# Pairing 128-slot and 64-slot expert passes chunk by chunk in a mixture-of-experts stage

## The chip, the cores and the metric

One NeuronCore of a Trainium2 chip runs the whole program. The metric is the device time in microseconds (us) of one execution, as the median of several runs.

## The reference

Two transformer blocks over 256 image tokens and 256 context tokens, width 1024, float32. Block 1 ends in a mixture of experts, and the change lies there alone:

```python
def moe_ffn(h, router, w1, w3, w2):
    shape = h.shape
    ht = h.reshape(-1, shape[-1])
    logits = (ht @ router).astype(jnp.float32)
    top_v, top_i = lax.top_k(logits, TOP_K)          # TOP_K = 2 of N_EXPERTS = 8
    wts = jax.nn.softmax(top_v, axis=-1)
    combine = jnp.sum(jax.nn.one_hot(top_i, N_EXPERTS, dtype=jnp.float32) * wts[..., None], axis=1).astype(h.dtype)
    ...
        return acc + cw[:, None] * swiglu(ht, e1, e3, e2), None    # swiglu: (silu(h @ w1) * (h @ w3)) @ w2
```

256 tokens choose 2 of 8 experts each. An expert's three matrices (1024 x 2816 twice, 2816 x 1024) are 33 units of 1 MB.

## The kernel before, in words

The experts are sorted by their number of tokens, and each gets a pass p = 0 to 7. A pass gathers its tokens into slots with a selection matrix, runs the expert, and scatters the result back. Passes 0 to 4 are full: 128 slots. Pass 1 (`WIDE`) takes 32 slots more on the side. Passes 5, 6 and 7 are narrow: 64 slots, for the three experts with the fewest tokens. Three more full passes stand behind a branch for experts with more tokens than slots; these inputs don't need them.

A pass has FC = 11 chunks c of 256 hidden columns. A chunk g = 11 p + c has three weight units: up 0, up 1 and down. TensorE's order is a software pipeline over all chunks of the run (`run_steps`): a step does the up product of chunk g, the turning (transposing) of the activations of chunk g-1, and the down product of chunk g-2.

A full chunk does float32 in three fast products, for which each weight unit is split first: `high` on ScalarE (ACT) copies `raw` to the rounded `w_hi`, and then `low` on VectorE (DVE) makes `w_lo = raw - w_hi`. A narrow chunk multiplies `raw` itself, in plain float32, so it has no split. SyncE loads the units into a ring of `RAW_RING` = 5 places; a place is free again when `low` has read it (full) or when TensorE has used it (narrow, wide). Split units have a ring of `W_RING` = 4 places.

All engines work in program order. In a full step, ACT and DVE put a split behind each unit that TensorE uses: behind unit s comes the split of unit s + `W_RING` (`split_behind`), so TensorE has up to three ready units ahead. `silu` (ACT) makes `e_sil` from a chunk's up product and `product` (DVE) makes `e_act`; after the turning, `columns_turned` copies it back as `eT_hi` (ACT) and `eT_lo` (DVE), for a narrow chunk as `eT_plain` (ACT alone). `gather` puts the next pass's tokens together in step c = 7, `half_high` and `half_low` copy them out as `xt_hi` and `xt_lo`. `output` copies a finished pass out in step c = 2; `scatter` on TensorE and `added` on DVE spread it over four steps.

Of the kernel before, what the change touches and what calls it, by code (L numbers as in the profile page):

```python
# [25 lines left out]
F32 = mybir.dt.float32  # L26
# [6 lines left out]
P = 128  # L33
# [10 lines left out]
EXPERTS = 8  # L44
# [260 lines left out]

def pass_units():

    out = []
    for passes in RUNS:
        for up, _, down in run_steps(passes):  # L310
            out += [("up", up, 0), ("up", up, 1)] if up is not None else []
            out += [("down", down)] if down is not None else []
    assert len(out) == PASSES_OF * EXPERT_UNITS
    return out
# [3 lines left out]
UNIT_AT = {key: m for m, key in enumerate(UNIT_LIST)}  # L318
RUN_END = tuple((passes[-1] + 1) * EXPERT_UNITS for passes in RUNS)


def run_last(r):
    return (RUNS[r][-1] + 1) * FC - 1
# [12 lines left out]
NARROW, SLOTS = range(5, EXPERTS), 64  # L336
HALF_GROUPS = P // SLOTS


def is_narrow(p):  # L340

    return p in NARROW
# [11 lines left out]

SPLIT_LIST = [m for m, key in enumerate(UNIT_LIST) if not is_narrow(unit_of_expert(key)[0])]
SPLIT_OF = {m: s for s, m in enumerate(SPLIT_LIST)}

# [6 lines left out]
def split_limit(r):  # L364

    return split_end(r) + (0 if is_narrow(RUNS[r][-1]) else W_RING - 1)


def split_behind(r, key):

    s = SPLIT_OF[UNIT_AT[key]] + W_RING
    return [s] if s < split_limit(r) else []
# [192 lines left out]
TURN_BANK, SCATTER_BANK = 2, 3  # L565
# [3 lines left out]
def build(nc, ctx, units, x_in, ctx_in, const_in, cols_in, wsm_in, gw2_in, lam_in, rope_in, out):  # L569
# [85 lines left out]
    picked = at("picked", A_GL + 2952, [P, 2, 3, EXPERTS])  # L655
    order, order_parts = at("order", A_AM + 320, [P, EXPERTS, EXPERTS]), at("order_parts", A_GL + 3888, [P, 3, EXPERTS, EXPERTS])
    xt_plain = at("xt_plain", A_ACTT, [P, 2, KT, P])
    selT_plain = at("selT_plain", A_GL + 1280, [P, 2, 2, P])
    eT_plain = at("eT_plain", A_GL + 1792, [P, 2, 256])
    ey_plain = at("ey_plain", A_OD, [P, 512])  # L660
# [13 lines left out]
    raw_more = [at(f"raw_more{i}", (A_V, A_GV)[i], [P, UNIT]) for i in range(2)]  # L674
    w_hi_more, w_lo_more = at("w_hi_more", A_X, [P, UNIT], F32R), at("w_lo_more", A_GG, [P, UNIT], F32R)
# [105 lines left out]
    hi_places = [w_hi[:, (first_w + i) % RING, :] for i in range(RING)] + [w_hi_more[:, :]]  # L781
    lo_places = [w_lo[:, (first_w + i) % RING, :] for i in range(RING)] + [w_lo_more[:, :]]
# [11 lines left out]
    def down_bank(p, h):  # L794

        return 4 + 2 * (p % 2) + h

    def up_bank(g):

        return 0 if g // FC == WIDE else (g + WIDE * FC) % 2  # L800

    def gather_bank(p, n):

        return SCATTER_BANK if p == WIDE + 1 else down_bank(p, n)
# [5 lines left out]
    def select_place(p):  # L810
        return sel if p < EXPERTS else sel_more[p - EXPERTS]
# [14 lines left out]
    def _(sp):  # L826
# [48 lines left out]
        load_more(RING + 1, lambda p: EXPERTS - p)  # L875
        ordered = {0: EXPERTS}
# [36 lines left out]
    def _(pool):  # L913
# [18 lines left out]
        def select_narrow(p):  # L932

            twice = const[:, C_IOTA:C_IOTA + SLOTS].unsqueeze(1).to_broadcast([P, HALF_GROUPS, SLOTS])
            for tt in range(2):
                pool.tensor_scalar(sel[:, tt, :].rearrange("p (j n) -> p j n", j=HALF_GROUPS), twice, route[:, tt, 4, p:p + 1],
# [12 lines left out]
        for p in range(1, EXPERTS):  # L949

            pool.wait_ge(esem("selT"), p)
# [15 lines left out]
    def _(act):  # L967
# [399 lines left out]
        def half_high(p, n):  # L1367
            act.wait_ge(esem("gathered"), 2 * p + n + 1)
            if is_narrow(p):
                act.activation(xt_plain[:, p % 2, 4 * n:4 * n + 4, 0:SLOTS],  # L1370
# [7 lines left out]
        def selection_turned(p):  # L1378
            act.wait_ge(esem("selT"), p + 1)
            if p >= 2:  # L1380
                act.wait_ge(esem("scattered"), 4 * (p - 1))
# [1716 lines left out]
```

## Time and profile before

| what | value |
|---|---|
| median of 3 runs | 1798.19 us (1795.9 to 1801.63) |
| the profiled execution's own time | 1800.37 us |
| its span | 1798.4 us |
| mean granted TensorE clock | 0.973 of full speed |
| TensorE matmul busy | 1694.8 us, 94% |
| DVE, ACT busy | 1015.4 us, 794.1 us |

The span is the time from the first to the last instruction of the profiled execution; the time of a run also has about 2 us around it. Busy times are sums over an engine's instructions, and they say nothing of what waited for what. Passes 0 to 7 lie between about 980 us and 1778 us of the span.

### The profile page before, as it was taken

Reading aid. Unit: us, or ns where it says so; the run is one execution under the profiler, and the core shown is the slowest. Engines: PE = TensorE matmul, PEld = TensorE weight load, DVE = VectorE, ACT = ScalarE, POOL = GpSimd, SP = SyncE. Lnnn points to the kernel's source line nnn. Section 1 sums busy time; section 2 is a strip of 40 time slices with the busy share of each in tenths; the row PEclk is TensorE's granted clock in tenths of the full one; section 3 lists DMA queues with packets and bytes.
Section 4 is the critical chain, followed back from the end, with each engine's and each line's share of the span. In section 5 each row is a group of like instructions: output and inputs, shape, how many; then the busy total and the mean of one; then the engine's idle time right before and its main releaser. Section 6 shows DMA issues by size and latency. Waiting matters only on the chain.

```text
span 1798.4 us, 25945 instructions
## 1 busy us (share of the span) xinstructions
PE 1694.8 (94%) x10337; PEld 1310.9 (73%) x10337; DVE 1015.4 (56%) x1403; ACT 794.1 (44%) x1225; POOL 55.0 (3%) x40
## 2 busy tenths in 40 slices
PE   6999989999999999999887999999999998889886
PEld 4877668988888888887677887777788887444442
DVE  3335656677677434643766986667799895101012
ACT  4416545622212223725546765556677774100101
POOL 0000000000000000000000530000000000000000
PEclk8999989999999999999978999999999999999998
DMA  8412053244467422231024977668999897899997
GB/s 332 150 71 71 1 201 145 79 185 170 185 237 263 179 94 94 80 117 48 24 71 151 357 287 258 237 235 354 344 351 360 343 360 295 327 421 421 420 421 327
DMA packets 56830, 407.53 MB, mean 227 GB/s; under 512 B 6322, under 2 KB 6450, under 8 KB 7808
## 3 DMA queue, kind: packets, MB, share of 16 engines
q1 hardware_dynamic: 56128, 404.38, 58.6%
q8 instruction: 85, 1.39, 0.3%
q0 software_dynamic: 288, 0.79, 0.1%
q10 hardware_dynamic: 288, 0.63, 0.1%
q14 instruction: 41, 0.34, 0.1%
HBM read 404.73 MB, written 1.05 MB: 226 GB/s over the span
## 4 chain that ended last, share of the span: by engine, by line
PE 82%; DMA 7%; DVE 5%; ACT 4%; issue 2%; SPq 0%; POOL 0%; DVEq 0%; ACTq 0%
PE psum L2243 60%; PE psum L2850 4%; DMA raw_more<-units 4%; DMA raw<-units 4%; PE psum L2860 2%; PE psum L2748 2%; PE psum L2806 1%; PE psum L2876 1%; PE psum L2888 1%; PE psum L2442 1%; PE psum L2269 1%; DVE w_lo L1551 1%; PE psum L2466 1%; PE psum L2538 1%; PE psum L2260 1%
## 5 line engine op out<-in xcount | busy, mean ns | idle before, releaser
L1551 DVE TENSOR_TENSOR w_lo<-raw,w_hi 128x1024 fp32r<-128x1024 f32 x130 | 153.0, 1220 | 144.9 <-ACT w_hi L980 144.6
L2243 PE MATMUL psum<-act_hi,w_hi 128*128 128x512 f32 (+1 forms) x608 | 221.1, 364 | 2.1 <-DVE w_lo L1551 2.1
L2243 PE MATMUL psum<-act_hi,w_lo 128*128 128x512 f32 (+1 forms) x608 | 218.7, 360 | 0.0
L2243 PE MATMUL psum<-act_lo,w_hi 128*128 128x512 f32 (+1 forms) x608 | 218.7, 360 | 0.0
L980 ACT ACTIVATE w_hi<-raw 128x1024 fp32r<-128x1024 f32 x130 | 130.3, 1053 | 161.8 <-DMA raw<-units 87.5
L2018 DVE TENSOR_TENSOR w_lo<-raw,w_hi 128x2048 fp32r<-128x2048 f32 x75 | 171.5, 2289 | 41.7 <-ACT w_hi L1360 41.4
L1360 ACT ACTIVATE w_hi<-raw 128x2048 fp32r<-128x2048 f32 x75 | 143.8, 1918 | 68.4 <-PE psum L2243 43.2
L2018 DVE TENSOR_TENSOR w_lo<-raw_more,w_hi 128x2048 fp32r<-128x2048 f32 x49 | 112.1, 2289 | 46.2 <-ACT w_hi L1360 46.0
L2243 PE MATMUL psum<-w_hi,act_hi 128*128 128x256 f32 (+1 forms) x368 | 130.2, 354 | 3.4 <-DVE w_lo L1551 1.7
L2243 PE MATMUL psum<-w_hi,xt_hi 128*128 128x512 f32 x332 | 132.1, 398 | 0.0
L2243 PE MATMUL psum<-w_lo,xt_hi 128*128 128x512 f32 x332 | 129.9, 391 | 0.0
L2243 PE MATMUL psum<-w_hi,xt_lo 128*128 128x512 f32 x332 | 129.7, 391 | 0.0
L2067 DVE TENSOR_TENSOR e_act<-e_sil,psum 128x256 f32<-128x256 f32 (+1 forms) x88 | 32.2, 366 | 172.4 <-ACT e_sil L1434 172.4
L2243 PEld LDWEIGHTS psum<-act_hi,w_hi 128*128 128x128 f32 x608 | 115.5, 190 | 19.1 <-DVE w_lo L1551 2.7
L2243 PEld LDWEIGHTS psum<-act_hi,w_lo 128*128 128x128 f32 x608 | 115.3, 190 | 17.6
L2243 PEld LDWEIGHTS psum<-act_lo,w_hi 128*128 128x128 f32 x608 | 115.4, 190 | 16.5
L2243 PE MATMUL psum<-w_lo,act_hi 128*128 128x256 f32 (+1 forms) x368 | 123.1, 334 | 0.0
L2243 PE MATMUL psum<-w_hi,act_lo 128*128 128x256 f32 (+1 forms) x368 | 123.0, 334 | 0.0
L1360 ACT ACTIVATE w_hi<-raw_more 128x2048 fp32r<-128x2048 f32 x49 | 94.0, 1918 | 65.7 <-DMA raw_more<-units 35.0
L1434 ACT ACTIVATE e_sil<-psum 128x256 f32<-128x256 f32 (+1 forms) x88 | 29.4, 334 | 197.5 <-PE psum L2850 193.4
L1608 DVE SCALAR_TENSOR_TENSOR folded<-raw,c_cols,folded 128x512 f32<-128x512 f32 x140 | 101.5, 750 | 3.3
L2243 PEld LDWEIGHTS psum<-w_hi,act_hi 128*128 128x128 f32 x368 | 69.8, 190 | 26.0 <-issue 12.0
(363 smaller groups left out, 3249.3 us busy)
## 6 DMA issues: line engine op xcount, KB each, us to landing
raw<-units SPq DMA_DIRECT2D x275, 1024.0 KB, 5.1
raw_more<-units SPq DMA_DIRECT2D x107, 1024.0 KB, 6.7
X<-ctx_in SPq DMA_DIRECT2D x1, 1024.0 KB, 8.5
X<-x_in SPq DMA_DIRECT2D x1, 1024.0 KB, 10.6
out<-X SPq DMA_DIRECT2D x2, 512.0 KB, 2.8
const<-const_in ACTq DMA_DIRECT2D x1, 524.0 KB, 7.4
rope<-rope_in POOLq DMA_DIRECT2D x2, 256.0 KB, 4.9
wsm<-wsm_in SPq DMA_DIRECT2D x1, 384.0 KB, 7.0
```

The costliest lines, as they stand in the source:

```text
L980: act.activation(w_hi[:, w_slot(i), part], raw[:, i % RING, part], ACT.Copy).then_inc(hi_ready, 1)
L1360: act.activation(w_place(m)[0], raw_place(m), ACT.Copy).then_inc(esem("w_high"), 1)
L1434: act.activation(e_sil[:, g % 2, 0:n], psum[:, up_bank(g), 0:n], ACT.Silu).then_inc(esem("sil"), 1)
L1551: ins = dve.tensor_tensor(w_lo[:, w_slot(i), part], raw[:, i % RING, part], w_hi[:, w_slot(i), part].bitcast(F32), ALU.subtract)
L1608: ins = dve.scalar_tensor_tensor(total, part, share, total, ALU.mult, ALU.add)
L2018: dve.tensor_tensor(lo, raw_place(m), hi.bitcast(F32), ALU.subtract).then_inc(esem("w_ready"), 1)
L2067: dve.tensor_tensor(e_act[:, g % 2, 0:n], e_sil[:, g % 2, 0:n], psum[:, up_bank(g), n:2 * n], ALU.mult).then_inc(esem("act"), 1)
L2243: ins = pe.matmul(dst, lhs(a), rhs(b), start=first and n == 0, stop=last and n == 2)
L2260: ins = pe.matmul(bank(key)[group, 0:256], c_cols[:, k, :], raw[:, n % RING, k * 256:(k + 1) * 256], start=k < 4, stop=k >= 4)
L2748: ins = pe.matmul(psum[:, gather_bank(p, n), (k % 4) * slots:(k % 4 + 1) * slots], src[:, tt, k * P:(k + 1) * P], select_place(p)[:, tt, 0 ...
L2850: ins = pe.matmul(psum[SLOTS * j:SLOTS * (j + 1), up_bank(g), 0:2 * P].rearrange("p (g n) -> p g n", g=2), xt_plain[:, p % 2, k, 0:SLOTS], ...
L2860: ins = pe.matmul(psum[SLOTS * h:SLOTS * (h + 1), down_bank(p, 0), :], eT_plain[:, g % 2, SLOTS * j:SLOTS * (j + 1)], weight[:, j * D_MODE ...
```

## The change

The passes get another order: the experts by rank 0, 1, 2, 5, 3, 6, 4, 7 (`PLACE_OF_RANK`), so that passes 0, 1, 2, 4, 6 are full and passes 3, 5, 7 narrow. From pass 2 on, a step of TensorE holds a full chunk and the narrow chunk of the same c beside it: up full, up narrow, turn full, turn narrow, down full, down narrow. The units are loaded in that order. The narrow side has buffers and PSUM banks of its own. The ring of loaded units has 7 places, and that of split ones 3.

Before pass 2 a split still stands `W_RING` units behind a used unit. From pass 2 on it stands in the step of its own unit (`splits_at`). The gather of the next two passes is cut into pieces, one or two of them in each of steps c = 7 to 10 (`gather_pieces`). The scatters of both passes of a pair lie in steps c = 2 to 9 of the next pair. DVE has 8 more memsets in pass 0 (`place_wanted`).

```diff
-RAW_RING, W_RING = 5, 4
-def run_steps(passes):
-
-    g0, g1 = passes[0] * FC, (passes[-1] + 1) * FC
-    for g in range(g0, g1 + 2):
-        yield g if g < g1 else None, g - 1 if g0 <= g - 1 < g1 else None, g - 2 if g0 <= g - 2 else None
+PLACE_OF_RANK = (0, 1, 2, 5, 3, 6, 4, 7)
+RAW_RING, W_RING = 7, 3
+NARROW, SLOTS = (3, 5, 7), 64
+FIRST_PAIR = 2
+def run_steps(r):
+
+    rows = []
+    for p in RUNS[r]:
+        if not is_narrow(p):
+            beside = (p + 1,) if is_narrow(p + 1) else ()
+            rows += [tuple(q * FC + c for q in (p,) + beside) for c in range(FC)]
+    for i in range(len(rows) + 2):
+        yield tuple(rows[j] if 0 <= j < len(rows) else () for j in (i, i - 1, i - 2))
...
-def split_behind(r, key):
-
-    s = SPLIT_OF[UNIT_AT[key]] + W_RING
-    return [s] if s < split_limit(r) else []
+def splits_at(r, key):
+
+    s = SPLIT_OF[UNIT_AT[key]]
+    if r == 0 and s >= SINGLE_SPLITS:
+        return [s]
+    return [s + W_RING] if s + W_RING < (split_limit(r) if r else SINGLE_SPLITS) else []
...
+def gather_pieces(r, p, c):
+
+    if r or p == 0 or is_narrow(p) or not 0 <= c - GATHER_STEP < 4:
+        return []
+    a = p + 1 if p == WIDE else p + 2
+    pieces = [[(a, 0)], [(a, 1)], [(a, 2), (a + 1, 0)], [(a + 1, 1), (a + 1, 2)]][c - GATHER_STEP]
+    return [piece for piece in pieces if piece[0] <= EXPERTS]
```

ScalarE's program in a step (`run`, ACT; DVE's has the same shape):

```diff
+            for ups, turned, downs in run_steps(r):
+                full = [g for g in ups if not is_narrow(g // FC)]
+                for g in full:
+                    p, c = divmod(g, FC)
...
+                    if p >= FIRST_PAIR:
+                        for q in outputs_at(r, p, c):
+                            output(q)
+                    for s in splits_at(r, ("up", g, 0)):
+                        high(s)
...
+                    for s in splits_at(r, ("up", g, 1)):
+                        high(s)
+                    if p != WIDE:
+                        silu(g)
+                if len(ups) == 2:
+                    for g in downs[:1]:
+                        for s in splits_at(r, ("down", g)):
+                            high(s)
+                    silu(ups[1])
+                for g in turned:
+                    columns_turned(g)
...
+                for g in full:
+                    p, c = divmod(g, FC)
+                    for q, piece in gather_pieces(r, p, c):
+                        half_high(q, piece) if piece < 2 else selection_turned(q)
```

And on TensorE, the wait of a turning (`turn_chunk`), which in a step with two chunks is, for the narrow one, a wait for the full one just ahead of it:

```diff
-            pe.wait_ge(esem("act"), g + 1)
-            if g:
-                wait_turned_columns(g - 1)
+            pe.wait_ge(esem("act"), CHUNK_AT[g] + 1)
+            for h in CHUNKS[max(CHUNK_AT[g] - 2, 0):CHUNK_AT[g]]:
+                wait_turned_columns(h)
```

ACT before, two steps of full pass 2, c = 7 and the start of c = 8. `w_hi` is a split, `xt_hi` the gathered tokens of pass 3 (`half_high`, both halves):

```order
L1360 ACTIVATE w_hi<-raw_more_149 128x2048
L1360 ACTIVATE w_hi<-raw_more_150 128x2048
L1360 ACTIVATE w_hi<-raw 128x2048
L1434 ACTIVATE e_sil<-psum 128x256
L1445 ACTIVATE eT_hi<-psum 128x256
L1360 ACTIVATE w_hi_more<-raw 128x2048
L1374 ACTIVATE xt_hi<-psum 128x512 x2
L1383 ACTIVATE selT<-psum 128x256
L1360 ACTIVATE w_hi<-raw 128x2048
```

ACT now, the pair of passes 2 and 3, the step c = 7 and the start of c = 8; `xt_hi` is the first half of pass 4's tokens:

```order
L1476 ACTIVATE w_hi<-raw_more_156 128x2048
L1476 ACTIVATE w_hi<-raw 128x2048
L1553 ACTIVATE e_sil<-psum 128x256
L1476 ACTIVATE w_hi<-raw_more_153 128x2048
L1551 ACTIVATE e_sil_plain<-psum 128x128
L1563 ACTIVATE eT_hi<-psum 128x256
L1561 ACTIVATE eT_plain<-psum 128x128
L1491 ACTIVATE xt_hi<-psum 128x512
L1476 ACTIVATE w_hi<-raw_more_155 128x2048
L1476 ACTIVATE w_hi<-raw_more_156 128x2048
```

The splits at the head of a step are now those of the step's own up units, and they stand behind the last copies of the step before; they used to be those of a unit four further on. The split of the down unit stands between the two `e_sil`.

DVE now, the same step; `w_lo` is the second half of a split:

```order
L2143 TENSOR_TENSOR w_lo<-raw,w_hi 128x2048
L2195 TENSOR_TENSOR e_act<-e_sil,psum 128x256
L2143 TENSOR_TENSOR w_lo<-raw_more_153,w_hi 128x2048
L2192 TENSOR_TENSOR e_act_plain<-e_sil_plain,psum 128x128
L2206 TENSOR_TENSOR eT_lo<-psum,eT_hi 128x256
L2153 TENSOR_TENSOR xt_lo<-psum,xt_hi 128x512
L2143 TENSOR_TENSOR w_lo<-raw_more_155,w_hi 128x2048
```

`eT_lo`, for which TensorE's turning of the narrow chunk waits, stands behind the split of the down unit and behind the narrow `e_act_plain`.

TensorE now, the start of each part of that step, with what it waits for:

```order
L3014 MATMUL psum<-raw_more_153,xt_plain 64x256 [waits more_arrived3]
L3055 MATMUL psum<-const,e_act 128x128 [waits e_eT_hi,e_eT_lo,e_act]
L3055 MATMUL psum<-const,e_act 128x128
L3052 MATMUL psum<-const,e_act_plain 128x128 [waits e_eT_lo,e_eT_hi,e_act]
L2392 MATMUL psum<-w_hi,eT_hi 128x512 [waits e_w_ready,e_eT_lo]
...
L3024 MATMUL psum<-raw_more_155,eT_plain 64x512 [waits more_arrived5,e_eT_hi]
...
L2897 MATMUL psum<-sel,h_hi 128x128 [waits e_xt_lo]
```

The last row is a gather piece: it stands behind the step's down products, and ACT's `xt_hi` copy waits for it.

## Rows read from the trace of the kernel before

**Rows 1.** Windows: length, busy PE, PEld, DVE, ACT, POOL, clock, DMA share, GB/s.

```profile
1331.00:1429.00 98.00, 98.00 (x460) 81.33 (x460) 86.78 (x64) 71.31 (x60) 1.89 (x2) 1.00 0.93 353
1613.00:1695.00 82.00, 74.06 (x495) 37.49 (x496) 6.25 (x16) 7.60 (x28) 0.00 (x0) 1.00 1.01 421
...
1216.66:1777.90 561.24, 529.73 (x2917) 363.23 (x2913) 280.08 (x238) 236.56 (x263) 7.22 (x8) 0.99 0.93 370
```

**Rows 2.** Timeline of TensorE (start, length), one step of full pass 3.

```profile
1348.33 0.39 PE L2243 MATMUL psum<-w_hi,xt_hi 128*128 128x512 f32 x1
...
1353.78 0.38 PE L2888 MATMUL psum<-const,e_act 128*128 128x128 f32 x2
1353.91 0.48 PE L2243 MATMUL psum<-w_hi,eT_hi 128*128 128x512 f32 x1
...
1356.74 0.39 PE L2806 MATMUL psum<-ey_hi,selT 128*128 128x512 f32 x1
...
1357.20 0.39 PE L2243 MATMUL psum<-w_hi,xt_hi 128*128 128x512 f32 x1
```

**Rows 3.** Timeline of ACT and DVE, the same step.

```profile
1347.42 0.38 ACT L1434 ACTIVATE e_sil<-psum 128x256 f32<-128x256 f32 x1
...
1350.73 0.41 DVE L2078 TENSOR_TENSOR eT_lo<-psum,eT_hi 128x256 fp32r<-128x256 f32 x1
...
1351.25 1.92 ACT L1360 ACTIVATE w_hi<-raw 128x2048 fp32r<-128x2048 f32 x1 [0.80 <-PE psum L2243]
1353.26 2.28 DVE L2018 TENSOR_TENSOR w_lo<-raw,w_hi 128x2048 fp32r<-128x2048 f32 x1
1353.97 1.92 ACT L1360 ACTIVATE w_hi_more<-raw 128x2048 fp32r<-128x2048 f32 x1 [0.80 <-PE psum L2243]
```

**Rows 4.** Timeline of a step of narrow pass 6.

```profile
1642.13 0.33 PE L2888 MATMUL psum<-const,e_act 128*128 128x128 f32 x1
1642.49 0.28 ACT L1442 ACTIVATE eT_plain<-psum 128x128 f32<-128x128 f32 x1
1642.55 0.29 DVE L2067 TENSOR_TENSOR e_act<-e_sil,psum 128x128 f32<-128x128 f32 x1 [3.40 <-ACT e_sil L1434]
1642.82 1.94 PE L2860 MATMUL psum<-raw,eT_plain 128*64 128x512 f32 x8 [0.37 <-ACT eT_plain L1442]
1644.69 1.12 PE L2806 MATMUL psum<-ey_plain,selT_plain 64*128 64x512 f32 x2
```

**Rows 5.** Timeline of TensorE after pass 6's gather, where units had come.

```profile
1674.86 1.94 PE L2860 MATMUL psum<-raw,eT_plain 128*64 128x512 f32 x8
1676.63 3.62 PE L2850 MATMUL psum<-raw_more,xt_plain 128*64 128x256 f32 x32
```

**Rows 6.** Timeline of a gather half beside pass 1, and a copy of one.

```profile
1175.49 0.33 PE L2748 MATMUL psum<-sel,h_hi 128*128 128x128 f32 x1
...
1177.33 0.45 PE L2243 MATMUL psum<-w_hi_more,xt_hi 128*128 128x512 f32 x1
1178.08 0.58 ACT L1374 ACTIVATE xt_hi<-psum 128x512 fp32r<-128x512 f32 x1
```

**Rows 7.** Windows and end of TensorE's gap between passes 4 and 5.

```profile
1525.50:1531.50 6.00, 0.00 (x0) 0.00 (x0) 3.06 (x4) 2.62 (x4) 0.00 (x0) 0.50 0.90 370
1531.50:1535.70 4.20, 4.15 (x11) 3.42 (x12) 0.52 (x2) 0.38 (x1) 0.00 (x0) 0.50 0.00 0
1531.55 0.45 PE L2888 MATMUL psum<-const,e_act 128*128 128x128 f32 x1 [8.28 <-DVE eT_lo L2078]
```

**Rows 8.** A shorter gap, its window after, and a window with less idleness.

```profile
973.20 0.45 PE L2748 MATMUL psum<-sel,h_hi 128*128 128x128 f32 x1 [3.13 <-POOL sel L929]
973.20:982.70 9.50, 9.50 (x40) 9.02 (x41) 6.41 (x5) 5.05 (x6) 0.00 (x0) 0.50 0.59 222
1724.40:1727.40 3.00, 1.35 (x8) 0.57 (x8) 0.29 (x1) 0.31 (x2) 0.00 (x0) 1.00 1.01 418
```

**Rows 9.** Timeline of DVE, an add in pass 6.

```profile
1645.85 0.75 DVE L2058 SCALAR_TENSOR_TENSOR y_moe<-psum,route,y_moe 128x512 f32<-128x512 f32 x1 [3.01 <-PE psum L2806]
```

More of the change, by code:

```diff
@@ new lines, in run @@
+                if len(ups) < 2:
+                    for g in downs[:1]:
+                        for s in splits_at(r, ("down", g)):
+                            high(s)
+                for g in full:
+                    p, c = divmod(g, FC)
+                    for q, piece in gather_pieces(r, p, c):
+                        half_high(q, piece) if piece < 2 else selection_turned(q)
+                    if c == GATHER_STEP and (p == 0 or r and p + 1 < PASSES_OF):
+                        columns_high(p + 1)
+                    if p == WIDE - 1 and c == GATHER_STEP + 1:
+                        wide_columns()
+                    if p == WIDE - 1 and c == GATHER_STEP + 2:
+                        wide_selection_turned()
@@ L2121, in run @@
-            output(RUNS[r][-1])
+            for ups, turned, downs in run_steps(r):
+                full = [g for g in ups if not is_narrow(g // FC)]
+                for g in full:
+                    p, c = divmod(g, FC)
+                    if p >= FIRST_PAIR:
+                        for q in outputs_at(r, p, c):
+                            output(q)
+                    for s in splits_at(r, ("up", g, 0)):
+                        low(s)
+                    if p < FIRST_PAIR:
+                        for q in outputs_at(r, p, c):
+                            output(q)
+                    for q, n in adds_at(r, p, c):
+                        added(q, n, SCATTER_BANK)
+                    if p == WIDE:
+                        product(g)
+                        wide_product(g)
+                    for s in splits_at(r, ("up", g, 1)):
+                        low(s)
+                    if p != WIDE:
+                        product(g)
+                if len(ups) == 2:
+                    for g in downs[:1]:
+                        for s in splits_at(r, ("down", g)):
+                            low(s)
+                    product(ups[1])
+                for g in turned:
+                    columns_turned(g)
+                if len(ups) < 2:
+                    for g in downs[:1]:
+                        for s in splits_at(r, ("down", g)):
+                            low(s)
+                for g in full:
+                    p, c = divmod(g, FC)
+                    for q, piece in gather_pieces(r, p, c):
+                        if piece < 2 and not is_narrow(q):
+                            half_low(q, piece)
+                    if c == GATHER_STEP and (p == 0 or r and p + 1 < PASSES_OF):
+                        columns_low(p + 1)
+                    if p == 0 and c == 0:
+                        places_ranked()
+                    if p == 0 and c == 1:
+                        columns_ordered()
+                    if p == 0 and c == 2:
+                        experts_ordered()
+                    if p == 0 and c == 3:
+                        ranked()
+                    if p == 0 and 4 <= c < 4 + EXTRA:
+                        next_task(c - 4)
+                    if p == 0 and c == 4 + EXTRA:
+                        dve.tensor_copy(task_i[:, :], task[:, :]).then_inc(sem("tasks"), 1)
@@ L2176, in next_task @@
                                           ALU.mult, ALU.add))
-            link(dve.tensor_reduce(top[:, 1:2], one[:, NARROW[0]:NARROW[-1] + 1], X_AXIS, ALU.add))
-            link(dve.scalar_tensor_tensor(place, top[:, 1:2].to_broadcast([P, 2]), float(P - SLOTS), place, ALU.mult, ALU.add))
+            for p in NARROW:
+                link(dve.scalar_tensor_tensor(place, one[:, p:p + 1].to_broadcast([P, 2]), float(P - SLOTS), place,
+                                              ALU.mult, ALU.add))
         low(0)
```

386 lines of the change are left out of this document (209 added, 177 removed).

## Prediction

> **What bounds the kernel now.** I read the windows of the passes first. Full pass 3 takes 98 us with TensorE busy for all of it at clock 1.00; DVE has 86.8 us of work beside it. Narrow pass 6 takes 82 us with DMA at a share of 1.01 and 421 GB/s, and TensorE busy for 74 of 82 us [rows 1]. So full passes are bound by TensorE and narrow ones by loading: 33 units in 82 us are 2.48 us a unit. That is the room in which the change moves. The stretch it rearranges begins with the first up product of pass 2 and ends with the last down product of pass 7: 561.2 us [rows 1].
>
> Next the timeline gives the parts of a step. TensorE's share of a full step: up 5.45 us (1348.33 to 1353.78), turning 0.13, down 2.83, scatter 0.46 [rows 2]; without the scatter 8.41. A narrow step where the units had already come: down 1.77 (1674.86 to 1676.63), up 3.6, turning some 0.25, together about 5.6 [rows 5]. Elsewhere it takes 2.48 x 3 = 7.45. A pair of separate steps thus costs 8.41 + 7.45 = 15.86 now. Together they are 14.0 us of TensorE or 14.9 us of loading, so on those two engines alone the pair would be cheaper.
>
> **A regular step of a pair.** The order of ACT and DVE adds a third chain. I follow one step from the start of its full up product (time 0), with durations and hand-overs from rows.
>
> - 5.45: up full ends; ACT gets going 0.19 later [rows 2, 3]. Its `e_sil` takes 0.38 and the next ACT instruction can follow after some 0.27: the `high` of the down unit runs from 5.9 to 7.8 (1.92).
> - DVE starts `low` 0.09 after `high` ends and takes 2.28 [rows 3]: to 10.2. Behind it stand the narrow `e_act_plain` (0.29, of which 0.25 show) and `eT_lo` (0.41) [rows 3, 4]: 10.8.
> - TensorE ended up narrow at 9.0 and turned the full chunk by 9.3. The turning of the narrow one waits for that `eT_lo`: it starts at 10.8, 1.5 us idle.
> - ACT copies `eT_plain` 0.36 later (0.28) [rows 4], and only then comes `high` of the next step's first up unit: 11.4 to 13.3. `low` ends at 15.7. The next up product starts at 15.75.
> - TensorE's own path from 10.8 (0.25 + 2.83 + 1.77) ends at 15.66.
>
> A regular step is 15.8 us, against 15.86 now: next to nothing is gained. Loading (14.9) is hidden with some slack, since a place is free at least 6 us before its unit is wanted in the next step. If `eT_lo` were not behind the down split, the step would be 15.2.
>
> **Where a step is late.** From pass 2 on no unit is split ahead of its step. So whatever ACT waits for at the end of a step delays the next up product by copy + `high` + `low`.
>
> - Gather pieces: down narrow ends at 15.66, a narrow scatter takes about 1.05 (1.12) [rows 4], a gather half 1.84 (1175.49 to 1177.33), the copy 0.58 [rows 6], then 1.92 + 0.09 + 2.28: 23.6, which is 7.8 over a regular step. Before, the splits stood ahead and only the gather itself cost. With the pieces of each step put in, the four steps of pair 1 (no narrow scatter there) cost 27.5, those of pair 2 30.6, and the three of pair 3, which gathers for pass 8 alone, 21.6. Sum 79.7.
> - Outputs at c = 2 stand ahead of the first split and wait for the last down product: 0.6 for the narrow copies (a copy of as many columns took 0.58 [rows 6]) and the chain again, 5.0 each, 15 for three pairs.
> - Scatters make the next up product 0.35 late (full), 0.94 (narrow) or 1.5 (wide, taken as 1.1 + 0.5), and the add of 0.75 [rows 9] between the two `low`s of a step another 0.5: about 21 in all, with the wide down products of the first two steps.
> - The first pair waits 4.9 for its first split, and the narrow gather of pass 3 now stands in pass 1: 4.0.
> - After the last up product two downs of each kind remain, the splits for them in the open: 15.3.
>
> 33 x 15.8 = 521.4. With 79.7 + 15 + 21 + 8.9 + 15.3 it is 661, against 561.2: **100 us more**.
>
> **Outside the stretch.** Pass 0: with three split places the next unit is ready some 1.2 us ahead (4.3 us of chain against 5.7 to 5.8 us of TensorE); four places had 2.8 us more. The routing work and eight memsets on DVE use that up: I take 4 us, between 0 and 8. Pass 1 has its wide products on TensorE besides, so its chain has more time: nothing there. The end: four more scatters and adds, but TensorE's scatters now stand ahead of the branch: 1 us. The seven loaded places hold nothing up.
>
> **The clock.** After the gap of 8.28 us between passes 4 and 5 the granted clock was 0.50, the lower level of 1.2 GHz, for 4.2 us more of dense work [rows 7]; that cost half of it, 2.1 us. After one of 3.13 us it was 0.50 for 9.5 us; with 1.65 us idle in 3 us it stayed at 1.00 [rows 8]. So the 1.5 us of a regular step shouldn't cost any clock, but the gaps of about 4.9 us should: 11 gathers, 3 outputs, 1 start, 15 gaps. At 2.1 us each, taken from the gap that has dense work around it, 30 us. The bounds are 0, and 3.8 each (57 us) if the lower level lasts as long as after the 3.13 us gap.
>
> The Trainium skill (TensorE: Matmul & The Clock Gate, HAM oscillation) tells of a matmul loop that waits once per tile and falls to the lower level each time, and charges half of all throttled time. The level fell for some 10.2 us in the case of rows 7, six of which were idle. By the page's charge 15 gaps would be 77 us and the time about 1980; the rows say that idle time at the lower level costs nothing, and I go by them.
>
> **The sum** on the profiled execution, whose span is 1798.4 and own time 1800.4: 100 + 4 + 1 + 30 = 135. Since the median is 1798.2, I forecast **1933 us**.
>
> **The rivals.**
> 1. *The clock stays up* in gaps of 5 us. For it: 1.65 us of idleness left it at 1.00. Against it: 3.13 us did not. 1903 us.
> 2. *The clock stays down longer*, as after the 3.13 us gap: 1960 us. Against it: what followed there was light work.
> 3. *The gather waits are half hidden*, because the chain from gather to split is shorter than I add up: about 1865 us.
> 4. *Faster: the engines meet at TensorE and loading.* Then a pair pass is 11 x 14.0 + 3.7 + 4.0 for the gathers (2 x 1.84 and about the same) + 6 for the scatters = 167.7, against 163.9 of loading; three are 503, with the ends 519, and the time is 1756. It takes that the first `low` of a step be done before TensorE's down products end: the order must let it start 5 us earlier than I find, in gather steps as well. That is where it decides. For it: ACT and DVE have under 9 us of work in 15. Against it: their order.
> 5. *It cancels out*: a regular step falls to the 14.9 us of loading (-30) and gathers and outputs cost only some 3 us each (+40 instead of 95), the clock stays up: 1798 + 0 to 20.
>
> **How the numbers follow.** Forecast 0.50, rival 1 0.17, rival 2 0.16, rival 3 0.06, rival 4 0.07, rival 5 0.04. The first three cases and their unknowns (clock 0 to 57, pass 0 0 to 8, and 15 either way on the waits) give 1885 to 1980, which holds over 0.8. A change of under 0.3% (5.4 us) can't be told from none. Faster is rival 4: 0.07; same is half of rival 5 and rests: 0.03; slower is the rest: 0.90.
>
> **What would show it.** In the changed kernel's trace: regular pair steps of 15.8 us from one full `e_sil` to the next; before the narrow turning an idle 1.5 us that ends with `eT_lo`; eleven steps of 23 to 28 us at the gathers, where the first up matmul waits for `w_lo`; the granted clock at 0.50 behind each; DMA well under 421 GB/s from pass 2 on. If steps are 15 us at the gathers too, or the first up matmul waits for nothing, the prediction is wrong. If the step is 14.9 with DMA at 421 GB/s, loading is the bound and not the order.

## The result and the profile after

The changed kernel takes 1940.2 us (median of 4 runs, 1938.8 to 1944.4). The kernel before took 1799.9 us beside it, so the ratio is 1.077, with a 95% interval of 1.073 to 1.081: 140 us slower. The forecast was 1933.

The head of the page of the changed kernel (engines with busy time, share of the span and instructions):

```profile
span 1937.2 us, 25977 instructions
PE 1739.5 (90%) x10337; PEld 1325.8 (68%) x10337; DVE 1018.8 (53%) x1416; ACT 791.5 (41%) x1225; POOL 47.3 (2%) x40
```

TensorE's busy time grew by 45 us, most of it from the lower clock, and the span by 139. The windows, with the columns of [rows 1]: pass 1, the stretch from the first up product of pass 2 to the last down product of pass 7, a regular step (its 15.9 us and half a microsecond before it), and a gather step in three pieces.

```profile
1087.00:1229.09 142.09, 137.07 (x1255) 99.25 (x1255) 84.34 (x73) 72.39 (x82) 3.13 (x4) 0.99 0.68 242
1229.09:1919.16 690.07, 570.02 (x2871) 373.85 (x2872) 281.92 (x234) 236.89 (x263) 3.13 (x4) 0.92 0.79 302
1461.00:1477.40 16.40, 15.15 (x84) 9.74 (x84) 7.74 (x6) 6.72 (x7) 0.00 (x0) 1.00 0.77 297
1599.65:1604.56 4.91, 0.01 (x2) 0.04 (x1) 3.13 (x3) 4.19 (x3) 0.00 (x0) 0.66 0.26 110
1604.56:1608.03 3.47, 3.47 (x8) 2.78 (x9) 2.71 (x2) 0.00 (x0) 0.00 (x0) 0.50 0.58 217
1608.03:1623.00 14.97, 13.72 (x74) 8.30 (x72) 3.25 (x4) 3.12 (x5) 0.00 (x0) 1.00 0.75 288
```

The second row stands against the last of [rows 1]: 690.1 us for what took 561.2. DVE and ACT have the same work in it as before (282 and 237 us), loading fell from 370 to 302 GB/s, and TensorE, which idled for 31.5 us of the stretch, now idles for 120. Beside TensorE and its weight loads, at a lower clock (mean 0.92 against 0.99), nothing is busier than before by more than 2 us. So most of the time went into waits. None of ACT's waits in the stretch is for a load.

A regular step in the timeline of the changed kernel (start, length, instruction, idle before it and what ended it):

```profile
1463.73 2.29 DVE L2143 TENSOR_TENSOR w_lo<-raw_more,w_hi 128x2048 fp32r<-128x2048 f32 x1 [1.38 <-ACT w_hi L1476]
...
1465.94 0.28 DVE L2192 TENSOR_TENSOR e_act_plain<-e_sil_plain,psum 128x128 f32<-128x128 f32 x1
1466.14 0.42 DVE L2206 TENSOR_TENSOR eT_lo<-psum,eT_hi 128x256 fp32r<-128x256 f32 x1
...
1466.70 0.30 PE L3052 MATMUL psum<-const,e_act_plain 128*128 128x128 f32 x1 [1.25 <-DVE eT_lo L2206]
1467.04 0.28 ACT L1561 ACTIVATE eT_plain<-psum 128x128 f32<-128x128 f32 x1 [1.17 <-PE psum L3052]
1467.21 3.70 ACT L1476 ACTIVATE w_hi<-raw 128x2048 fp32r<-128x2048 f32 x2
...
1469.15 4.49 DVE L2143 TENSOR_TENSOR w_lo<-raw,w_hi 128x2048 fp32r<-128x2048 f32 x2 [2.60 <-ACT w_hi L1476]
...
1471.63 0.51 PE L2392 MATMUL psum<-w_hi,xt_hi 128*128 128x512 f32 x1
```

Read it downwards and it is one chain: down split on DVE, the narrow `e_act_plain`, `eT_lo`, the narrow turning (idle 1.25 us), `eT_plain`, and only then the split of the next step's first up unit, which ends when TensorE is through with its down products (the last row has no wait). The step takes 15.9 us.

A gather step in the same view:

```profile
1599.69 0.60 ACT L1491 ACTIVATE xt_hi<-psum 128x512 fp32r<-128x512 f32 x1 [7.41 <-PE psum L2897]
1600.18 3.70 ACT L1476 ACTIVATE w_hi<-raw 128x2048 fp32r<-128x2048 f32 x2
1602.12 2.29 DVE L2143 TENSOR_TENSOR w_lo<-raw,w_hi 128x2048 fp32r<-128x2048 f32 x1 [1.11 <-ACT w_hi L1476]
...
1604.56 0.77 PE L2392 MATMUL psum<-w_hi,xt_hi 128*128 128x512 f32 x1 [4.90 <-DVE w_lo L2143]
...
1605.12 0.63 PE L2392 MATMUL psum<-w_lo,xt_hi 128*128 128x512 f32 x1
...
1608.30 0.39 PE L2392 MATMUL psum<-w_hi,xt_hi 128*128 128x512 f32 x1
```

ACT stands idle for 7.41 us in front of a copy of 0.60 us, with a split of already loaded units queued behind it. TensorE then waits 4.90 us, and after that wait a matmul is modelled at 0.63 us and the windows above show the granted clock at 0.50 for 3.5 us of dense work. The changed kernel has 15 such gaps of 4.7 to 5.9 us from the start of pass 2 to the last up product (11 gathers, 3 outputs, the start), and behind each of them the clock is at the lower level. A sixteenth, of 4.6 us, lies behind the last up product, where the splits stand in the open; the clock was at 0.50 there too.

### The profile page after: what moved, and what is told of

The parts are those of the page before. It is cut to its first block, busy times and chain, and to the rows that moved or that the text cites. A ratio compares the mean times of both kernels' runs of the same rounds, so it can differ in the third digit from the quotient of the medians.

```text
span 1937.2 us, 25977 instructions
## 1 busy us (share of the span) xinstructions
PE 1739.5 (90%) x10337; PEld 1325.8 (68%) x10337; DVE 1018.8 (53%) x1416; ACT 791.5 (41%) x1225; POOL 47.3 (2%) x40
## 3 DMA queue, kind: packets, MB, share of 16 engines
HBM read 406.83 MB, written 1.05 MB: 211 GB/s over the span
## 4 chain that ended last, share of the span: by engine, by line
PE 71%; DVE 12%; ACT 8%; issue 7%; DMA 1%; SPq 0%; POOL 0%; DVEq 0%; ACTq 0%
PE psum L2392 53%; DVE w_lo L2143 5%; ACT w_hi L1476 5%; PE psum L3024 3%; PE psum L2897 2%; PE psum L2968 1%; DMA raw<-units 1%; PE psum L3040 1%; PE psum L2591 1%; PE psum L2418 1%; DVE w_lo L1676 1%; PE psum L2615 1%; PE psum L2687 1%; DVE eT_lo L2206 1%; PE psum L2693 1%
## 5 line engine op out<-in xcount | busy, mean ns | idle before, releaser
L2143 DVE TENSOR_TENSOR w_lo<-raw_more,w_hi 128x2048 fp32r<-128x2048 f32 x94 | 214.5, 2290 | 121.8 <-ACT w_hi L1476 121.5
L2392 PE MATMUL psum<-w_hi,xt_hi 128*128 128x512 f32 x440 | 193.3, 439 | 82.8 <-DVE w_lo L2143 82.6
L2143 DVE TENSOR_TENSOR w_lo<-raw,w_hi 128x2048 fp32r<-128x2048 f32 x71 | 162.0, 2289 | 100.3 <-ACT w_hi L1476 100.1
L1476 ACT ACTIVATE w_hi<-raw_more 128x2048 fp32r<-128x2048 f32 x94 | 178.0, 1909 | 42.8 <-PE psum L2392 19.6
L2392 PE MATMUL psum<-w_lo,xt_hi 128*128 128x512 f32 x440 | 185.9, 423 | 0.0
L2392 PE MATMUL psum<-w_hi,xt_lo 128*128 128x512 f32 x440 | 183.6, 417 | 0.0
L2392 PEld LDWEIGHTS psum<-w_hi,xt_hi 128*128 128x128 f32 x440 | 91.4, 208 | 121.9 <-issue 91.3
L1553 ACT ACTIVATE e_sil<-psum 128x256 f32<-128x256 f32 x55 | 20.9, 380 | 280.4 <-PE psum L2392 280.4
L2392 PEld LDWEIGHTS psum<-act_hi,w_hi 128*128 128x128 f32 x608 | 115.5, 190 | 18.9 <-DVE w_lo L1676 2.4
L2195 DVE TENSOR_TENSOR e_act<-e_sil,psum 128x256 f32<-128x256 f32 x55 | 23.0, 418 | 161.2 <-ACT e_sil L1553 161.2
L2392 PEld LDWEIGHTS psum<-w_hi,xt_lo 128*128 128x128 f32 x440 | 91.0, 207 | 21.6
```

Of the source, the lines that this page charges most:

```text
L1476: act.activation(w_place(m)[0], raw_place(m), ACT.Copy).then_inc(esem("w_high"), 1)
L1553: act.activation(e_sil[:, parity(g), :], psum[:, up_bank(g), 0:256], ACT.Silu).then_inc(esem("sil"), 1)
L2143: dve.tensor_tensor(lo, raw_place(m), hi.bitcast(F32), ALU.subtract).then_inc(esem("w_ready"), 1)
L2195: dve.tensor_tensor(e_act[:, parity(g), :], e_sil[:, parity(g), :], psum[:, up_bank(g), 256:512], ALU.mult).then_inc(esem("act"), 1)
L2392: ins = pe.matmul(dst, lhs(a), rhs(b), start=first and n == 0, stop=last and n == 2)
```

## The experiments

Experiments 1 to 5 are the changed kernel with one edit each. Experiments 6 and 8 join several edits, 9 and 10 change one thing in experiment 8, and 7 is the kernel before with other rings. Before took 1801.5 us beside experiments 1 to 4, 1804.3 beside 5 to 7, 1802.6 beside 8 and 9, 1803.7 beside 10. A "step" runs from one full `e_sil` to the next.

### 1. Dummy matmuls in the 15 gaps

```diff
+        def keep_busy(g):
+            pe.wait_ge(esem("act"), CHUNK_AT[g] + 1)
+            for _ in range(18):
+                pe.matmul(psum[:, up_bank(g), :], h2_hi[:, 0, 0:P], h2_hi[:, 0, 0:512], start=True, stop=True)
...
+                    if r == 0 and (p >= FIRST_PAIR and (c == 1 or gather_pieces(r, p, c)) or p == WIDE and c == FC - 1):
+                        keep_busy(g)
```

> The changed kernel, with 18 dummy matmuls of 512 columns (some 4.1 us) put into each of the 15 gaps of about 4.9 us in which TensorE waits for a split; no wait and no order is changed otherwise. Theory (the lower clock behind each gap costs work time): the granted clock stays at 1.00 through passes 2 to 7, and the 68 us that TensorE worked at the lower level behind the 15 gaps become 34: 1940 - 34 = 1906 us, between 1900 and 1914. Rival (the gaps cost their waiting alone, the clock is hidden by the same waits): 1935 to 1945. The waits themselves stay: steps of 23 to 24 us at the gathers.

Measured: 1911.8 us (2 runs), ratio 1.062 (1.058 to 1.065), 28 us under the changed kernel. The timeline of one gap in this kernel, and the windows of the gap and of what follows it. The view begins inside the gap: its first row has the last 12 of the 18 dummy matmuls, which began at 1613.36.

```profile
1614.80 2.90 PE L3104 MATMUL psum<-h_hi 128*128 128x512 f32 x12
...
1618.43 0.47 PE L2392 MATMUL psum<-w_hi,xt_hi 128*128 128x512 f32 x1 [0.73 <-DVE w_lo L2143]
```

```profile
1614.80:1618.40 3.60, 2.90 (x13) 2.07 (x11) 2.48 (x3) 2.96 (x2) 0.00 (x0) 1.00 0.01 5
1618.40:1624.00 5.60, 5.57 (x24) 4.35 (x24) 2.75 (x2) 0.00 (x0) 0.00 (x0) 1.00 0.76 269
```

The up product still waits for the same `w_lo`, but the clock is 1.00 behind the gap. Gather steps fell from 24.2 to 26.9 us to 22.1 to 24.1, output steps from 22.7 to 23.9 us to 20.9 to 21.0; all others stayed. The sixteenth gap was not filled, and the clock fell there as before. The lower clock is worth 28 us and the waits are not made by it. Rival 1 of the prediction is what this kernel shows, not what the change did.

### 2. The narrow turning behind the full down product

```diff
-                for g in turned:
+                if ups:
+                    for i in range(max(len(turned), len(downs))):
+                        for g in turned[i:i + 1]:
+                            turn_chunk(g)
+                        for g in downs[i:i + 1]:
+                            down_chunk(g)
+                for g in () if ups else turned:
                     turn_chunk(g)
-                for g in downs:
+                for g in () if ups else downs:
                     down_chunk(g)
```

> The changed kernel with TensorE's order inside a pair step altered: turn full, down full, turn narrow, down narrow. The wait of the narrow turning for eT_lo is then hidden behind down full. Theory (the next up product waits for a chain on ACT and DVE that begins with the narrow turning: eT_plain, high, low): the turning starts 2.3 us later, and so does the whole chain, a regular step goes from 15.9 to about 18.0, gather steps get about 0.5 shorter; 1940 + 30 = 1970, up to 2020 if the clock now falls in regular steps too. Rival (TensorE's own idleness before the narrow turning is what a regular step loses): 1.5 us less per regular step, 22 of them, 1905 us.

Measured: 1966.4 us (1 run), 26 us over the changed kernel. In this kernel's timeline:

```profile
1476.92 0.28 ACT L1561 ACTIVATE eT_plain<-psum 128x128 f32<-128x128 f32 x1 [3.45 <-PE psum L3052]
...
1479.03 4.49 DVE L2143 TENSOR_TENSOR w_lo<-raw,w_hi 128x2048 fp32r<-128x2048 f32 x2 [4.87 <-ACT w_hi L1476]
...
1481.47 0.47 PE L2392 MATMUL psum<-w_hi,xt_hi 128*128 128x512 f32 x1 [2.71 <-DVE w_lo L2143]
```

The idle 1.25 us of TensorE is gone, and a longer one has come: `eT_plain` is later, the split queued behind it too, and the next up product waits 2.71 us. TensorE did nothing extra; it only released ACT later. Part of the 26 us is the clock: regular steps took 19.7 us and not the 18.0 that I had expected, and TensorE worked for 90.5 us at 0.50 up to the last up product, against 68.4 in the changed kernel. Half of the difference, 11 us, is an estimate of its share.

### 3. The gather copies behind the next step's up splits

ACT's half (DVE's `half_low` in the same way):

```diff
+            held = []
...
+                    for q, piece in held:
+                        half_high(q, piece) if piece < 2 else selection_turned(q)
+                    held = []
                     if p != WIDE:
                         silu(g)
...
-                    for q, piece in gather_pieces(r, p, c):
-                        half_high(q, piece) if piece < 2 else selection_turned(q)
+                    if p < FIRST_PAIR:
+                        for q, piece in gather_pieces(r, p, c):
+                            half_high(q, piece) if piece < 2 else selection_turned(q)
+                    else:
+                        held += gather_pieces(r, p, c)
```

> The changed kernel, with the copies of a gather piece (xt_hi, xt_lo, selT) on ACT and DVE moved from the end of their step to behind the two up splits of the next step. Theory: the first split of a step no longer waits for the gather; the 11 gather steps lose 5.0 us each and their gaps, so also 2.3 us of lower clock each: 1940 - 55 - 25 = 1860 us, between 1845 and 1875. The gaps at the outputs (3) and at the first pair (1) stay. Rival (gather steps are long for TensorE's own work, or for loading): over 1925 us.

Measured: 1862.5 us (2 runs), ratio 1.034 (1.030 to 1.038): 78 us won by the place of the short copies in eleven steps (15 on ACT and 6 on DVE). Gather steps take 17.4 to 18.9 us. Against experiment 1, where the clock doesn't fall in these steps either, that is 5.1 us a step (mean 18.2 against 23.3); the other 22 us are the clock (23.3 against 25.4). In this kernel's timeline the split goes ahead of the copy:

```profile
1569.77 3.70 ACT L1476 ACTIVATE w_hi<-raw 128x2048 fp32r<-128x2048 f32 x2
...
1577.27 0.60 ACT L1491 ACTIVATE xt_hi<-psum 128x512 fp32r<-128x512 f32 x1 [3.79 <-PE psum L2912]
```

Over half of the 140 us hangs on what stood in front of a split on ACT.

### 4. Five loaded places

```diff
-RAW_RING, W_RING = 7, 3
+RAW_RING, W_RING = 5, 3
...
-        load_more(RING + 2, lambda p: EXPERTS - p)
-        load_more(RING + 3, lambda p: EXPERTS - p)
```

> The changed kernel with five places for loaded units instead of seven, split places still three. Theory (loading is well hidden in the pairs, every place is free some 6 us before its unit is wanted): no change beyond 0.5%, 1935 to 1950 us. Rival (the seven places are what keeps the pairs supplied): 20 us slower or more, with TensorE or ACT waiting for DMA.

Measured: 1940.3 us (4 runs, 1934.4 to 1947.6). The seven places neither cost nor give anything in this order: a unit is split only when its own step begins.

### 5. The splits a whole ring ahead again

```diff
-    if r == 0 and s >= SINGLE_SPLITS:
-        return [s]
-    return [s + W_RING] if s + W_RING < (split_limit(r) if r else SINGLE_SPLITS) else []
+    return [s + W_RING] if s + W_RING < (split_limit(r) if r else split_end(0)) else []
```

and the split at a used down unit stands behind `columns_turned` of both chunks.

> The changed kernel with the splits of the pairs again one ring length ahead (behind each used unit the split of the unit three split places on, as in passes 0 and 1), the one behind a down product standing after the turned columns. TensorE's order is that of the changed kernel. Theory: the next up product no longer waits for anything at the end of a step, so the 15 gaps and their clock go (11 x 5 + 3 x 4.5 + 5 + 34 = 108 us), but the wait of the narrow turning for eT_lo stays, 1.9 us, and keeps a regular step at 15.8: 1832 us, between 1815 and 1850. Rival (loading or the three split places bound the pairs): no better than 1880.

Measured: 1896.8 us (2 runs), ratio 1.051 (1.043 to 1.058). The time missed my 1832 by 65. The gaps of 5 us were gone, but most steps, regular ones too, took 18 to 21 us. Waits in this kernel from 1240 to 1780 us (us in total, times, longest):

```profile
ACT w_hi L1474 <- DMA raw_more<-units: 84.6, 33, 5.2
ACT w_hi L1474 <- PE psum L2382: 84.4, 25, 4.9
...
PE psum L3042 <- DVE eT_lo L2200: 70.4, 27, 4.2
...
ACT w_hi L1474 <- DMA raw<-units: 63.2, 21, 5.3
```

TensorE stood idle for 73.5 us of this stretch, and 70.4 of them are the third row: the wait of the narrow turning, 2.6 us on average where it was 1.25. What makes `eT_lo` late are waits in front of it. A split waits for a load 54 times, 148 us, up to 5.3 us each, and for TensorE to free one of the three split places 25 times, 84.4 us. I had counted on free split places and had not looked at when a unit is requested. The first unit of the next step is requested only as this step begins, when a place of the ring comes free, so it has not landed when its split's turn comes; ACT stands in `high` until it lands, and `e_sil`, `eT_hi` and `eT_plain`, whose inputs are there, are queued behind it. The granted clock, which I had taken for restored, fell 20 times from pass 2 on. An estimate from these numbers: 0.7 us more idleness than my 1.9 in 33 steps is 23 us, and half of the 73 us that TensorE worked at 0.50 up to the last up product is 36, together 59 of the 65.

### 6. The same with the narrow turning late

Edits 5 and 2 together.

> The kernel before this one (splits ahead) with the narrow turning behind the full down product. Here the splits no longer hang on the turning, so the same move that made the changed kernel slower should now pay: TensorE's step is 14.05 us, loading 14.9, a regular step 14.9 to 15.2. Theory: 33 steps lose 0.7 to 0.9 each, more where a scatter makes the step TensorE's anyway: 1832 - 30 to - 45, 1785 to 1805 us, level with the kernel before the change or below it. Rival (the order of the turning does not matter once splits are ahead): the same as with splits ahead alone.

Measured: 1831.5 us (4 runs), ratio 1.014 (1.009 to 1.020). My 1785 to 1805 was too low. The waits for loads are still there (now 207 us between 1240 and 1780 us, as 88 waits); those of a split for its place are nearly gone (1.3 us where they were 84.4), and TensorE's for `eT_lo` are 42.8 us. The direction is the point: the edit that cost 26 us in experiment 2 gives 65 us here. Whether TensorE may turn late hangs on whether the split that feeds it stands ahead of or behind that turning's copy.

### 7. The rings alone

The kernel before, in its old order, with the other rings; the two further loaded places lie where the fourth split unit lay, and the first pass's tokens are copied out (`columns_high`) behind the first three splits:

```diff
-RAW_RING, W_RING = 5, 4
+RAW_RING, W_RING = 7, 3
```

> The kernel before the change with its rings alone changed: seven places for loaded units, three for split ones, no pairs. Theory: pass 0 is about 6 us longer, as in the changed kernel, because the routing work on DVE uses up what is ready ahead; full passes else unchanged at 8.4 us a step, narrow ones still bound by loading: 1800 + 6 = 1806, and up to 10 us less if the two more loaded places shorten the gap of 8.3 us between passes 4 and 5: 1796 to 1808. Rival (three split places alone make every full step late): 11 steps x 4 passes x 1 us, 1840 us.

Measured: 1791.75 us (10 runs), ratio 0.993 (0.990 to 0.995): 0.7% faster, and 4 us under my 1796 to 1808. Pass 0 took 99.3 us instead of 93.2, just as in the changed kernel. But the gap of [rows 7] is gone: the last step of pass 4 (from one full `e_sil` to the next) fell from 18.2 to 10.1 us, and in this kernel's windows the stretch around the seam reads

```profile
1522.00:1545.00 23.00, 22.82 (x151) 15.67 (x151) 8.96 (x11) 6.87 (x12) 0.00 (x0) 1.00 0.86 328
```

In the old order the new rings are worth 12.6 us (1804.3 to 1791.75). That can't be set off against the 140 us: experiment 4 shows that two of the seven places are worth nothing in the pairs' order. But it is what a paired order has to beat. The seven loaded places and the three split ones were not tried one by one.

### 8. An order made for the pairs

In ACT's and DVE's step: the second up split, then outputs and the earlier gather copies, `silu` full, down split, `silu` narrow, `eT_hi`, the first up split of the *next* step, `eT_plain`. The core of it on ACT:

```diff
+def first_after(r, i):
+
+    rows = [ups for ups, _, _ in run_steps(r)]
+    if r or i + 1 >= len(rows) or not rows[i + 1] or rows[i + 1][0] // FC < FIRST_PAIR:
+        return []
+    return [SPLIT_OF[UNIT_AT["up", rows[i + 1][0], 0]]]
...
-                for g in turned:
+                for g in turned[:1]:
+                    columns_turned(g)
+                if len(ups) == 2:
+                    for s in first_after(r, i):
+                        high(s)
+                for g in turned[1:]:
                     columns_turned(g)
```

with edits 2 and 3, and the outputs (on DVE also the adds of the scatters) behind the second up split.

> The changed kernel with one order for ACT and DVE in a pair step made for it: second up split of this step, outputs and gather copies of the step before, silu, down split, narrow silu, eT_hi, first up split of the NEXT step, eT_plain; on TensorE the narrow turning stands behind the full down product. With splits a whole ring length ahead, ACT waited 187 to 216 us for DMA, since the first unit of the next step is only asked for when this step begins; here its split comes some 9.7 us into the step, when it has landed. Theory (the order of ACT and DVE was the cause, not pairing): TensorE's step is 14.05, loading 14.9, a regular step about 14.9; 33 x 14.95 = 493, gathers 11 x 2.0, ends some 20 = 535 against 561 before, with pass 0 and pass 1 +10: 1800 - 16 = 1784, between 1770 and 1795 us. Rival (pairing itself costs, by PSUM, ports or the clock): above 1810.

Measured: 1814.9 us (12 runs), ratio 1.005 (1.003 to 1.008); 31 us over my 1784. Regular steps took 15.4 us. In this kernel's timeline:

```profile
1489.05 1.90 ACT L1484 ACTIVATE w_hi<-raw 128x2048 fp32r<-128x2048 f32 x1
...
1490.99 2.29 DVE L2166 TENSOR_TENSOR w_lo<-raw,w_hi 128x2048 fp32r<-128x2048 f32 x1 [1.38 <-ACT w_hi L1484]
...
1493.43 0.47 PE L2428 MATMUL psum<-w_hi,eT_hi 128*128 128x512 f32 x1 [0.72 <-DVE w_lo L2166]
```

The first split of the next step is early now. The one that is late next is the down split: it stands behind `silu` full, so it begins only when the up product is done, and the full down product waits for its `w_lo`.

### 9. That order with both turnings early

```diff
-                if ups:
+                if ups and len(turned) < 2:
...
-                for g in () if ups else turned:
+                for g in () if ups and len(turned) < 2 else turned:
                     turn_chunk(g)
-                for g in () if ups else downs:
+                for g in () if ups and len(turned) < 2 else downs:
                     down_chunk(g)
```

> The staggered order with TensorE's turnings both ahead of the down products, as in the changed kernel. Theory (the narrow turning waits 1.5 us or more for eT_lo of the full chunk turned just before it, now on TensorE's own path): a regular step 15.7 instead of 14.9, 33 steps, 20 to 30 us slower than the staggered kernel. Rival (TensorE's idleness there is used up elsewhere): within 5 us of it.

Measured: 1831.2 us (2 runs), ratio 1.014 (1.007 to 1.021), 16 us over experiment 8, 0.5 to 0.6 us in nearly every step, and a little less than I said. TensorE's wait for the narrow turning, over 1230 to 1800 us of this kernel (us, times, longest), is back in each of the 33 steps:

```profile
PE psum L3088 <- DVE eT_lo L2229: 41.0, 33, 1.3
```

### 10. The down split first

Experiment 8, with the down split behind the second up split, on ACT and DVE:

```diff
+                        for d in downs[:1]:
+                            for s in splits_at(r, ("down", d)):
+                                high(s)
...
-                    for g in downs[:1]:
-                        for s in splits_at(r, ("down", g)):
-                            high(s)
```

> The staggered kernel with the split of the down unit moved from behind the full silu to behind the second up split. In the staggered run the down split began only at the end of the full up product (silu stands ahead of it), its w_lo ended 4.5 us later, and the full down product waited for it 1.0 us in every step. Theory (that wait is the last one on the path of a regular step): steps of 15.35 and 15.8 go to 14.9 (then loading, 14.9, and TensorE, 14.6 to 14.8, bound together), gather steps from 18.2 to 17.1: 0.45 x 5 + 0.9 x 17 + 1.1 x 11 = 30 us off, 1815 - 30 = 1785, between 1777 and 1795. Rival (loading already bounds the staggered steps at a share of 0.96): under 8 us off.

Measured: 1783.75 us (6 runs, 1780.7 to 1788.4), ratio 0.989 (0.986 to 0.992): 1.1% faster than the kernel before, and 156 us under the change as made, with the same number of instructions on each engine. Against experiment 7 (ratio 0.993, 0.990 to 0.995), the old order with the same rings, it is only 0.4% ahead, 6 to 8 us. So pairing has made up its loss, and next to nothing is shown beyond that. The page's head and three windows of this kernel:

```profile
span 1783.8 us, 25977 instructions
PE 1698.3 (95%) x10337; PEld 1306.5 (73%) x10337; DVE 1023.2 (57%) x1416; ACT 792.7 (44%) x1225; POOL 49.3 (3%) x40
```

```profile
1240.00:1430.00 190.00, 187.60 (x1056) 126.25 (x1053) 100.40 (x81) 85.50 (x94) 5.28 (x4) 1.00 0.97 382
1430.00:1600.00 170.00, 168.87 (x927) 113.78 (x928) 93.08 (x77) 78.28 (x86) 0.00 (x0) 1.00 0.99 401
1600.00:1740.00 140.00, 139.98 (x769) 93.26 (x767) 80.88 (x68) 63.76 (x70) 0.00 (x0) 1.00 1.00 415
```

TensorE is busy for 98.7% to 100% and DMA for 97% to 100% at once. This is the state in which rival 4 had put the pairs. Regular steps take 14.4 us, scatter steps mostly 14.9 to 15.9, gather steps 15.6 to 17.4. ACT still waits for loads here, 30 times and 99.9 us between 1240 and 1740 us, and TensorE hardly feels it: a sum of waits tells nothing until it is seen whose work stands behind them.

## Why the prediction was right

The time (1933 against 1940.2) and the mechanism came out as said; that the sum came so close is in part that small errors cancel (below). By its own steps, in the changed kernel's trace and with experiment 1 for what the clock adds:

| term | predicted | measured |
|---|---|---|
| regular pair step | 15.8 us | 15.9 us |
| gather steps of pairs 1, 2, 3, over a regular step | 27.5, 30.6, 21.6 | 27.9, 31.4, 22.1 (experiment 1) |
| outputs at c = 2, each | +5.0 | +5.0 (experiment 1) |
| scatter steps outside the gathers: full, narrow, wide | +0.85, +1.4, +2.0 | +1.05, +1.4, +2.1 |
| start of pass 2 and narrow gather | 8.9 | pass 1: 142.0 against 133.0 us, +9.0 |
| pass 0 | +4 | +6.2 |
| behind the last down product | +1 | -2.5 (18.0 against 20.5 us) |
| clock, 15 gaps | 30 us | 28 to 34 us, by the stretch 31.7 |
| narrow turning, idle | 1.5 us | 1.25 us |

**The sum.** The profiled spans differ by 1937.2 - 1798.4 = 138.8 us; I had 135. The stretch, from the first up product of pass 2 to the last down product of pass 7, is 690.1 us in the changed kernel and 658.4 in experiment 1, so 31.7 of it is the clock (29.9 from the first to the last full `e_sil`, 654.7 against 624.8). It is 690.1 - 561.2 = 128.9 longer than before, or 97.2 without the clock, where the prediction had 91 (its 100 less the 8.9 that lie in pass 1). Of the 6 us more, 3.5 are in the 32 steps from `e_sil` to `e_sil`: +4.2 in the regular step (32 x 0.13), +1.7 in the gathers and some -2.5 in the scatters. The other 2.6 are at the end of the stretch, where I had sized the open splits at 15.3. Pass 1 adds 9.0, pass 0 6.2, the end -2.5, and the part before pass 0 -2.8, where nothing was changed on the path: 97.2 + 31.7 + 9.0 + 6.2 - 2.5 - 2.8 = 138.8. So 6 us too few in the stretch, 2 in pass 0 and 2 for the clock stand against 3.5 too many at the end and the 2.8 before pass 0, which I had not forecast.

**The order is the cause**, and not loading or the sum of work. Experiments 3 and 10 show it: they move instructions, take none away, and give back 78 and 156 us (clock included). Loading is ruled out for the changed kernel by its trace, in which ACT never waits for a load from pass 2 on, and by experiment 4. With the order of experiment 10 the same 33 pair steps meet at TensorE and loading.

**The clock** was sized right. The mechanism is told apart by experiment 1: the gaps stayed as waits, 28 us came back. The lower level lasted 6.83 us at 13 of the 15 gaps and 10.24 at two; the dense work in it was 68.4 us, and half of that is 34 us, 2.3 a gap against my 2.1 from [rows 7]. The Trainium skill (TensorE: Matmul & The Clock Gate, HAM oscillation) charges half of all throttled time. By that the prediction's estimate for 15 gaps was 77 us, and with the lengths measured here an estimate would be 55 (109.3 us, halved). The trace does not agree: TensorE idled for 41 of the 109.3 us anyway.

**The rivals.** Rivals 1 and 2 (clock up, or down longer) fall with experiment 1 and the lengths above: the dense work at 0.50 was 4.6 us a gap on average and 6.2 at most, against the 9.5 of [rows 8]. The prediction doesn't say where its bound of 3.8 us a gap comes from; half of 9.5 is 4.75, and the range would have ended some 14 us higher. Rival 3 (waits half hidden) falls with the gaps, which are 4.7 to 5.9 us and not half of that. Rival 5 (a regular step of 14.9, gathers at 3 us each) falls with the first two lines of the table. Rival 4 asked for an order that lets the first `low` start earlier; experiment 10 has it and ends at 1784, where rival 4 was put at 1756. The 28 us between them: the first two pairs took 173.3 us each there against the rival's 167.7 (17 us over three pairs), pass 0 6.2 more than before, and pass 1 with its narrow gather 4.1 more.

**What the prediction passed over.** It treated the rings as harmless and said nothing of a gain. Experiment 7 shows one, at the seam between full and narrow passes. In the changed kernel it can't show, since there is no such seam. Pass 0 is some 6 us longer in the changed kernel and in experiment 7 alike. The latter has the rings but not the eight memsets, so the memsets that I had counted in are not what costs.

**What my experiments missed.** Twice I took the next wait for none. In experiments 5 and 6 the loaded unit wasn't there when its split was to be made, and in experiment 5 often no split place was free either; in experiment 8, the down split was late behind `silu`. Both were to be read before: the first from the SyncE requests, the second from the row of the up product's end.

**Open.** Whether seven loaded and four split places would do better was not tried: a split unit takes two places of memory, so they need 15, where both kernels have 13. What makes the first pass 6 us longer with these rings is not shown either. Experiment 2 has a single run, and experiments 1, 3, 5 and 9 two each; the sign of experiment 2 rests on its timeline too. The shortfall of experiment 5 is summed up from its trace and was not taken apart by a further run.

## What to carry to other kernels

When two kinds of work share in-order engines, write down for each short copy what it waits for and what stands behind it. A copy of 0.6 us that waits for the last product of a step cost 5.1 us, and some 7 with the clock that it brought down, when the next weight split was queued behind it, eleven times over, though ACT and DVE were busy for 41% and 53% of the span. Before judging a reordering by its sums of work (which here allowed 14.9 us a step), follow one step from hand-over to hand-over on every engine; the late item moves from one instruction to the next, as experiments 5 and 8 found, until in experiment 10 TensorE and loading were what was left.

Giving an instruction an earlier place helps only if its data can be there: a prefetched split that waits for its own load blocks all that is queued behind it, as 54 times in experiment 5. And the same edit on TensorE (turning late) was -65 us in one order and +26 us in another, so it can't be tried once and dropped.

## What the runs showed of the hardware that I had not expected

- At all 15 idle gaps of 4.7 to 5.9 us the granted clock dropped to 0.50, at 13 of them for 6.83 us, some of it inside the gap itself. Idle times of 1.25 us, one in each of 33 steps, never brought it down. In experiment 2 three waits of 2.7 us did, and of eight waits of 2.1 to 2.2 us five did and three did not: a scatter step took 19.7 us in the one case and 18.2 in the other. A wait's length alone doesn't settle it: in experiment 7 the clock was at 0.50 twice, for 3.41 us each, in narrow passes, with no wait of TensorE over 0.4 us in the 6 us before.
- 18 dummy matmuls a gap, of which the result is thrown away, held the clock at 1.00 and brought back 28 us.
- Two steady streams ran at full share at once: TensorE 139.98 of 140 us and DMA 1.00 at 415 GB/s in experiment 10, nearly as much as loading had in narrow pass 6 (421 GB/s) [rows 1].
